# Opening stage of a two-layer transformer kernel: order of x scaling, vector copy, first weight split and warm-up matmuls

**Profiler page.** The page is one execution under the profiler, slowest core; times in us unless marked ns, Lnnn a source line. Parts: engine busy times, 40 slices in busy tenths (PEclk is TensorE's granted clock), DMA queues, the critical chain, the costliest instruction groups (busy, mean ns, idle before and its releaser), DMA issues.

```text
span 1568.3 us, 21648 instructions
## 1 busy us (share of the span) xinstructions
PE 1378.4 (88%) x6749; PEld 974.6 (62%) x6750; DVE 1065.9 (68%) x1003; ACT 862.5 (55%) x885; POOL 230.2 (15%) x176
## 2 busy tenths in 40 slices
PE   5988899999898688679996889889999999888886
PEld 5976778888777544446564444445888788444442
DVE  4897654444574777267774776776888888876775
ACT  4334444434533565346663665665777677666663
POOL 0690000000000300020000500600600600500000
PEclk9995999999999799889998999999999999999999
DMA  9731045555407499737774899999999899899993
GB/s 321 240 108 54 28 147 188 187 187 188 135 25 297 137 389 396 264 136 260 259 251 161 309 393 395 393 397 392 394 376 336 319 372 366 319 392 395 393 394 126
DMA packets 200611, 424.26 MB, mean 271 GB/s; under 512 B 9886, under 2 KB 46962, under 8 KB 200562
## 3 DMA queue, kind: packets, MB, share of 16 engines
q1 hardware_dynamic: 195732, 419.57, 74.3%
q10 hardware_dynamic: 4830, 4.00, 0.8%
HBM read 422.49 MB, written 1.05 MB: 270 GB/s over the span
## 4 chain that ended last, share of the span: by engine, by line
PE 65%; DVE 16%; ACT 9%; issue 5%; DMA 3%; ACTq 1%; DVEq 1%; POOL 0%; SPq 0%; POOLq 0%
PE ps L1578 14%; PE ps L1580 14%; PE ps L1579 14%; DVE w_lo L1007 7%; PE ps L2021 5%; ACT w_hi L555 5%; PE ps L2022 4%; DMA raw<-in_moe_w_up 2%; DVE raw L1075 2%; PE ps L1979 2%; PE ps L2090 2%; PE ps L2127 2%; PE ps L2141 2%; DVE raw L1447 1%; ACT raw L853 1%
## 5 line engine op out<-in xcount | busy, mean ns | idle before, releaser
L1007 DVE TENSOR_TENSOR w_lo<-raw,w_hi 128x2048 fp32r<-128x2048 f32 x266 | 599.9, 2286 | 164.3 <-ACT w_hi L555 164.1
L555 ACT ACTIVATE w_hi<-raw 128x2048 fp32r x266 | 505.1, 1914 | 124.5 <-PE ps L2022 39.3
L1578 PE MATMUL ps<-w_hi,ra 128*128 128x512 f32 (+2 forms) x704 | 276.3, 393 | 20.3 <-issue 11.9
L2021 PE MATMUL ps<-w_hi,ra 128*128 128x512 f32 x490 | 208.8, 426 | 93.9 <-DVE w_lo L1007 79.8
L1579 PE MATMUL ps<-w_lo,ra 128*128 128x512 f32 (+2 forms) x704 | 268.7, 382 | 0.0
L1580 PE MATMUL ps<-w_hi,ra 128*128 128x512 f32 (+2 forms) x704 | 268.7, 382 | 0.0
L2021 PEld LDWEIGHTS ps<-w_hi,ra 128*128 128x128 f32 x490 | 93.8, 191 | 189.3 <-DVE w_lo L1007 141.5
L1001 DVE TENSOR_TENSOR w_lo<-raw,w_hi 128x2048 fp32r<-128x2048 f32 x62 | 142.7, 2306 | 93.7 <-ACT w_hi L550 93.5
L2022 PE MATMUL ps<-w_lo,ra 128*64 128x512 f32 x490 | 195.2, 398 | 0.0
L1578 PEld LDWEIGHTS ps<-w_hi,ra 128*128 128x128 f32 (+1 forms) x704 | 130.8, 186 | 69.4 <-issue 31.9
L550 ACT ACTIVATE w_hi<-raw 128x2048 fp32r<-128x2048 f32 x62 | 118.6, 1918 | 73.6 <-PE ps L1580 68.4
(11 more groups left out here) (276 smaller groups left out, 1666.7 us busy)
## 6 DMA issues: line engine op xcount, KB each, us to landing
raw<-in_moe_w_up SPq DMA_DIRECT2D x112, 1024.0 KB, 8.7
raw<-in_moe_w_gate SPq DMA_DIRECT2D x112, 1024.0 KB, 8.8
raw<-in_moe_w_down SPq DMA_DIRECT2D x112, 1024.0 KB, 9.5
raw<-in_ffn_w_gate SPq DMA_DIRECT2D x22, 512.0 KB, 3.9
raw<-in_ffn_w_up SPq DMA_DIRECT2D x22, 512.0 KB, 4.9
raw<-in_ffn_w_down SPq DMA_DIRECT2D x11, 1024.0 KB, 4.8
raw<-in_nsa_conv_w_in SPq DMA_DIRECT2D x9, 1024.0 KB, 11.9
raw<-in_gmlp_w_in SPq DMA_DIRECT2D x8, 1024.0 KB, 5.1
```

What stands on the lines that cost most here:

```text
L555: a.activation(w_hi[:, p % PARTS, :], moe_raw(e, p, b), ACT.Copy).then_inc(hi_done, n)
L1007: v.tensor_tensor(w_lo[:, p % PARTS, :], moe_raw(e, p, b), w_hi[:, p % PARTS, :].bitcast(F32), ALU.subtract).then_inc(lo_done, n)
L1578: t_.matmul(dst, lh, rh, start=start, stop=False)
L2021: t_.matmul(dst, both, rh, start=start, stop=False)
```

**Old kernel.**

| | before |
|---|---|
| median of 3 runs | 1568.47 us |
| profiled execution | 1570.18 us, span 1568.3 us |
| PE busy | 1378.4 us (88%) |
| DVE busy | 1065.9 us (68%) |
| ACT busy | 862.5 us (55%) |
| HBM traffic | 270 GB/s over the span |
| chain that ended last | PE 65%, DVE 16%, ACT 9%, issue 5%, DMA 3% |

**Reference program.**

```python
def rms_norm(x, g):
    xf = x.astype(jnp.float32)
    y = xf * lax.rsqrt(jnp.mean(xf * xf, axis=-1, keepdims=True) + EPS)
    return (y * g.astype(jnp.float32)).astype(x.dtype)
...
def reference(x, norm_mix_pre, ...):
    h = x
    for layer in range(DEPTH):
        i = layer // 2
        u = rms_norm(h, norm_mix_pre[layer])
        if layer % 2 == 0:
            m = mixer_nsa_conv(u, nsa_conv_w_in[i], ...)     # proj = u @ w_in, attention, GLU and a causal convolution
        else:
            m = mixer_gmlp(u, gmlp_w_in[i], ...)
        h = h + rms_norm(m, norm_mix_post[layer])
        u = rms_norm(h, norm_ffn_pre[layer])
        if layer % 2 == 0:
            f = swiglu(u, ffn_w_gate[i], ffn_w_up[i], ffn_w_down[i])
        else:
            f = moe_swiglu(u, moe_w_router[i], ...)
        h = h + rms_norm(f, norm_ffn_post[layer])
    return h
```

**Change tried.** In the first `pre_norm` VectorE scales both halves of x before it copies the vectors out of PSUM; TensorE transposes the first half of xn, then the vectors, then the second half. ScalarE and VectorE each do four of the eight copies of x, then the split of weight unit 0, then the other four. TensorE issues 22 warm-up matmuls before the transposes and 16 after them, into bank 6. The very first product waits for the copies of x two by two instead of for all.

```diff
@@ scalar, pre_norm
-                if k is not None:
-                    split_hi(k)
                 for c in range(KC):
+                    if n == 0 and c == 4:
+                        split_hi(k)
                     if c % 2 == 0:
                         act.wait_ge(xT_ps, 4 * n + c // 2 + 1)
@@ vector, pre_norm
-                if k is not None:
-                    split_lo(k)
+                if n == 0:
+                    dve.wait_ge(vec_ps, 1)
+                    v.tensor_copy(vec[:, :], ps[:, 7, 0:V_ROWS]).then_inc(vec_sb, 1)
+                    v.tensor_copy(cw, ps[:, 7, P:P + CC * CONV_W]).then_inc(vec_sb, 1)
+                    dve.wait_ge(vec_sb, 2)
                 g0 = (V_MIX, V_FFN)[n % 2] + KC * (n // 2)
                 for c in range(KC):
+                    if n == 0 and c == 4:
+                        split_lo(k)
                     if c % 2 == 0:
                         dve.wait_ge(uh_done, 4 * n + c // 2 + 1)
@@ vector, opening
-            dve.wait_ge(vec_ps, 1)
-            v.tensor_copy(vec[:, :], ps[:, 7, 0:V_ROWS]).then_inc(vec_sb, 1)
-            v.tensor_copy(cw, ps[:, 7, P:P + CC * CONV_W]).then_inc(vec_sb, 1)
             pre_norm(0, 0)
@@ tensor
-            def keep_warm(n):
+            def keep_warm(n, bank=7):
 
                 for _ in range(n):
-                    t_.matmul(ps[:, 7, 0:P], ident[:, :], ident[:, :], start=True, stop=True)
+                    t_.matmul(ps[:, bank, 0:P], ident[:, :], ident[:, :], start=True, stop=True)
@@ tensor, pre_norm
                 for t in range(T):
+                    if n == 0 and t == 1:
+                        pe.wait_ge(vec_in, 16 * VEC_LOADS)
+                        t_.transpose(ps[:, 7, 0:V_ROWS], vec_rows[0:V_ROWS, :], ident[0:V_ROWS, 0:V_ROWS])
+                        t_.transpose(ps[:, 7, P:P + CC * CONV_W], cw_rows[0:CC * CONV_W, :],
+                                     ident[0:CC * CONV_W, 0:CC * CONV_W]).then_inc(vec_ps, 1)
                     pe.wait_ge(xn_done, 2 * n + t + 1)
@@ tensor, opening
             pe.wait_ge(consts, 1)
-            pe.wait_ge(vec_in, 16 * VEC_LOADS)
-            t_.transpose(ps[:, 7, 0:V_ROWS], vec_rows[0:V_ROWS, :], ident[0:V_ROWS, 0:V_ROWS])
-            t_.transpose(ps[:, 7, P:P + CC * CONV_W], cw_rows[0:CC * CONV_W, :],
-                         ident[0:CC * CONV_W, 0:CC * CONV_W]).then_inc(vec_ps, 1)
+            keep_warm(22, 6)
             pre_norm(0)
-            pe.wait_ge(ul_done, 4)
-
-            def cols_proj(dst, h, l, c0):
+            keep_warm(16, 6)
+
+            def cols_proj(dst, h, l, c0, first=False):
 
                 for c in range(KC):
+                    if first and c % 2 == 0:
+                        pe.wait_ge(ul_done, c // 2 + 1)
                     last = mm3(dst, h[:, c, c0:c0 + P], l[:, c, c0:c0 + P], uT_h[:, c, :], uT_l[:, c, :], c == 0, c == KC - 1)
...
-                    last = cols_proj(ps[:, 4 + k, i * S:i * S + S], h, l, i * P)
+                    last = cols_proj(ps[:, 4 + k, i * S:i * S + S], h, l, i * P, k == 0 and i == 0)
```

**Estimate beforehand.** The opening was taken as bound by one chain from weight unit 0's landing through splits and low copies to TensorE's first product; 3.1 + 1.3 = 4.4 us off 1568.47 gave 1564.1 us, range 1560.8 to 1568.3.

**Effect.** Run time went down by 1.0%.

| | before | after |
|---|---|---|
| median | 1568.47 us | 1553.02 us (1550.71 to 1555.07) |
| span of the profiled execution | 1568.3 us | 1553.2 us |
| records in the profile | 21648 | 21800 |

The kernel is faster by 15.5 us: ratio 0.9898, 95% interval 0.9882 to 0.9914.

What follows compares the result with a forecast made beforehand.

Steps and rivals of the forecast that it cites:

- The gain should pass through.: Behind the opening, where VectorE picks up TensorE's result at 65.5 us: the opening's gain, 4.4 us, should carry through.
- The first product of TensorE at about 17.9 us, 3.1 us earlier.: Opening: eight low copies of x leave the chain before TensorE's first product, which moves from 21.04 us, gaining 3.1 us.
- Full pace from the first product: Opening: about 23 matmuls run at 0.12 us instead of 0.21, worth 2.1 us; chance 6 in 10, 1.3 on average.
- The way to slower, more time at the lowered clock.: At 117 to 157 us: lowered clock grows by half, costing 10 us, ending about 1574 us; chance of slower 0.05.

**Why the prediction missed.**

- **The measured cause.** The kernel went from 1568.5 to 1553.0 us, and the opening gave 4.1 us of it. The largest single part is a wait of TensorE's that shrank at 850 us, where its program goes from one expert's code to the next one's: 12.01 us of idle time before and 5.40 after. One instruction of its sequencer makes the difference, the branch at the end of the loop over the experts, which took 7.07 us before and 0.23 us after. Four loads of 16384 bytes on the instruction queue lay in the wait before and two after. With the new order alone the wait was 11.85 us, the branch 6.67 us and the time 1560.9 us. With the new order and the 38 warm-up matmuls shrunk to one column they were 5.35 us, 0.22 us and 1553.4 us. So with the new order in place, what buys the 6.5 us is that the matmuls stand in TensorE's program, not their 128 columns. The same 38 one-column matmuls in the kernel before bought nothing of it (11.64 us, a branch of 7.00 us). The Trainium skill, "Runtime: NRT & Kernel Launch", section "Instruction fetch mechanics", says that code is refilled in 16 KiB blocks and that a taken branch to code outside the loaded window waits for a load. The trace agrees: the packets have that size, and two of them start while the branch of 7.07 us lasts, none while the one of 0.23 us does.
- **"The gain should pass through."** This step failed. The forecast took everything behind 65 us to be carried along unchanged, since the source there is the same, and put changes of the later waits at nothing. The 4.1 us were carried roughly (a lead of 2.9 to 4.6 us between 119 and 495 us), but two lengths behind them changed: the wait at 850 us, 6.5 us, and the loop of the small experts, where TensorE's wait at the head of a turn fell from 1.67 to 1.56 us, 3.0 us over 25 turns. The loop's wait was 1.67 us in the three kernels whose VectorE program had the old length and order and 1.55 to 1.56 in the three in which it is one instruction longer, the run without warm-up among them; in the trace a pause of 0.12 us of VectorE's sequencer has moved off the path. This is a match over six kernels, not a run with that instruction alone.
- **The first product of TensorE at about 17.9 us, 3.1 us earlier.** Right: 17.57 us. Weight unit 0 landed 0.3 us earlier and gave the difference. Four of VectorE's eight low copies of x were done before it split the unit, and TensorE never waited for the other four.
- **Full pace from the first product, if the warm-up holds over the idle time behind it (6 in 10, 2.1 us).** It didn't hold. The granted clock was 1.00 from 7.4 to 17.6 us and then, behind 2.29 us in which TensorE stood idle, 0.50 (its lower level, 1.2 GHz) to 21.0 us; the products are 0.21 us apart until 21.14 us. But the slow stretch was 3.6 us long instead of 5.0, and this gave 0.6 us of the 2.1. With one-column matmuls it was 4.2 us, and the opening gave 3.8 us against 4.1; the medians are 1553.4 and 1553.0 us. So the width of the warm-up matmuls is worth 0.3 us in the opening, one trace against one, and nothing that shows in the time. Without any such matmuls the granted clock was 0.50 at 17 to 21 us, the slow pace lasted to 23.8 us and the opening gave 2.9 us.
- **The way to slower, more time at the lowered clock.** It didn't come. The low stretches of the kernel before add up to 109 us and those after to 112, and they lie elsewhere: at 140 to 160 us the granted clock was 0.61 before and 0.99 after, at 160 to 180 us 0.83 before and 0.66 after.
- **The size of the whole.** 4.1 us in the opening, 6.5 at the branch and 3.0 in the loop are 13.6 of the 15.4 us of lead. The other 1.8 us build up between 65 and 840 us, where the low stretches of the clock shift. From 65 to 840 us the lead grew by 2.6 us in all in the kernel after. It also grew, by 2.1 and 2.6 us, in the two kernels with the old order and 38 or 64 one-column matmuls, and by 4.4 and 5.5 us in the two with the new order and no or one-column warm-up. So this part differs from trace to trace, and it comes without the change too; nothing here shows it to be the change's.
- **What stays open.** Why the branch is short in two of the six kernels. The length of TensorE's program alone does not decide it: with 38 one-column matmuls in the kernel before, the program is longer by the same 151 instructions and its code is loaded at the same places, and the wait was 11.6 us. The short branch may need VectorE's extra instruction too, or the new order, or a moment at which the loads come; each kernel has one trace, and nothing tells whether the branch is the same in every execution. The kernel before with VectorE's wait added was not tried.

**What to carry to other kernels.**

When a change near the start adds or removes instructions, look in the page for idle time marked "issue" behind branches and loop heads, and ask whether loads on the instruction queue lie in it: such waits can change by several us though their source is untouched (6.6 us here), and a forecast should widen its range on both sides for them. The view of the branch's source line shows how long it took each time. After a result, lay the same instructions of both traces beside each other and read the lead over time; a jump far from the edit is no gain of the edited stage. To tell the work of a warm-up from its place in the program, shrink its matmuls to one column and also take them out: the one keeps the program's length, the other doesn't. Compare the lead of several traces before a part of 2 us is called a gain.

**What the runs showed of the hardware.**

- The branch back to the head of the loop over the experts took 6.67 to 7.07 us once in four kernels, and at most 0.24 us in all its eight executions in two. With it TensorE stood idle for 11.6 to 12.0 us, with four 16384-byte loads on the instruction queue, and without it for 5.4 us, with two. Loads on that path began about 5 us apart (846.42, 851.96, 856.80 us).
- 64 more float32 matmuls in TensorE's program, 255 recorded instructions, brought one more load of 16384 bytes and left the others at the same instructions, within 5 records for the first three.
- A sequencer's pause of 0.12 us sat at one place of VectorE's loop body in the kernel before and at another in the kernel after. It costs 0.11 us a turn or nothing, by what stands behind it.
- A granted clock of 1.00 at the start of these traces can be the absence of a record. The trace of the kernel before has no record of the clock before 25.96 us, that with the one-column warm-up none before 21.70 us; the profile gives 1.00 there, while 256-column matmuls ran 0.21 us apart, as they do at a recorded 0.50 in the kernel after (17.6 to 21.0 us).
